# The first layer's gated embedding computed on raw fp32 weights, three chunks to a place

## What was changed

The projection and gate chunks of layer 0 are marked raw: no cast, no residual. Their products read the raw chunk and fp32 columns (`x_f`, `p_raw`) in one pass of 184 columns. The bank is read directly: ScalarE copies the projection out of it, VectorE scales the gate out of it. Ten chunks lie three to a triple (in the raw, high and low buffers), in four places. Casts before the gate stop at its first chunk; those of the next block start in the gate's loop at the fourth of ten turns, one a turn.

```diff
-            _stage(("proj", _l), [DT] * 2, _raw)
-            _stage(("gate", _l), [DT] * DT, _raw)
+            _stage(("proj", _l), [DT] * 2, True)
+            _stage(("gate", _l), [DT] * DT, True)
...
+N_GATE, N_IN2 = FIRST["proj", 0], FIRST["in", 2]
+GATE_TRIPLES = -(-(N_IN2 - N_GATE) // 3)
+def _turn(n):
+    if n < N_GATE:
+        return n - N_WIN
+    if n < N_IN2:
+        return N_GATE - N_WIN + (n - N_GATE) // 3
+    return N_GATE - N_WIN + GATE_TRIPLES + n - N_IN2
+def later(n, turns):
+    return max(k for k in range(n, N_ATTN + 1) if _turn(k) <= _turn(n) + turns)
...
-    return WIN_ORDER[(n - N_WIN) % RING_WIN]
+    return WIN_ORDER[_turn(n) % RING_WIN]
...
+    if N_GATE <= n < N_IN2:
+        return _triple(n), (n - N_GATE) % 3
...
-            return n + RING_WIN - 1
+            if n < N_WIN or later(n, RING_WIN - 1) >= N_ATTN:
+                return n + RING_WIN - 1
+            return later(n, RING_WIN - 1)
...
-            dst = x_f[:, m, 0:W] if nu == 5 else x_parts(nu, m)[0]
+            dst = x_f[:, m, 0:W] if nu in (3, 5) else x_parts(nu, m)[0]
...
             for m in range(DT):
                 n = n0 + 4 * m
                 for q in range(4):
-                    split_hi(act, ahead_of(n + q) - 2)
+                    split_hi(act, min(ahead_of(n + q) - 2, N_GATE - 1) if f == 1 else
+                             ahead_of(n + q) - 2)
...
+        def gate_block(pe, bank, n, b, x, first, last):
+            return pe.matmul(ps[:, bank, 0:W], raw_of(n)[:, b * P:(b + 1) * P], x, start=first,
+                             stop=last)
         def gate_pe(pe):
-            pe.wait_ge(p_lo_ready, 1)
+            pe.wait_ge(p_in[0], 16)
...
                 if m >= 4:
-                    pe.wait_ge(side_used, SIDE["proj", 0, m - 4] + 1)
+                    pe.wait_ge(ple_ready, m - 3)
...
-                pe.wait_ge(side_used, (SIDE["proj", 0, m + 4] if m < 4 else
-                                       SIDE["gate", 0, m - 4]) + 1)
+                if m < 4:
+                    pe.wait_ge(ple_ready, m + 5)
+                else:
+                    pe.wait_ge(z_ready, m - 3)
...
-                    mm = block(pe, WIN, m % 4, n0 + m, k, x_of(nu, k), k == 0, k == DT - 1)
+                    mm = gate_block(pe, m % 4, n0 + m, k, x_f[:, k, 0:W], k == 0, k == DT - 1)
...
         def gate_act(act):
-                side_copy(act, ("proj", 0, m), ps[:, m % 4, W:W2])
-                split_hi(act, n0 + 3 + m // 2)
+                act.copy(ple[:, m, :], ps[:, m % 4, 0:W]).then_inc(ple_ready, 1)
...
-                if m < DT:
-                    split_hi(act, ahead_of(n0 + m))
+                if m > 2:
+                    split_hi(act, N_IN2 + m - 3)
         def gate_dve(dve):
-            for m in range(DT):
-                side_add(dve, ("proj", 0, m), ps[:, m % 4, 0:W], ple[:, m, :])
-            split_lo(dve, n0 + LO_AHEAD_GATE - 1)
-            side_add(dve, ("gate", 0, 0), ps[:, 0, 0:W], g_win[0][:])
             norm_dve_end(dve, nu)
...
-                    if m > 0:
-                        if m > 1:
-                            dve.wait_ge(t_ready, m - 1)
-                        side_add(dve, ("gate", 0, m), ps[:, m % 4, 0:W], z)
-                    dve.tensor_tensor(z, z, inv_of(WIN), ALU.mult).then_inc(z_ready, 1)
+                    dve.wait_ge(chunk_done, n0 + m + 1)
+                    if m > 1:
+                        dve.wait_ge(t_ready, m - 1)
+                    dve.tensor_tensor(z, ps[:, m % 4, 0:W], inv_of(WIN), ALU.mult
+                                      ).then_inc(z_ready, 1)
...
-                split_lo(dve, n0 + m + LO_AHEAD_GATE)
+                if m > 2:
+                    split_lo(dve, N_IN2 + m - 3)
```

More of the change, by code:

```diff
@@ L178 @@
     SIDES += [("in", _f, u) for u in range(2 * FT)] + [("out", _f, m) for m in range(DT)]
-    if _f == 1:
-        SIDES += [("proj", 0, m) for m in range(DT)] + [("gate", 0, m) for m in range(DT)]
 SIDE = {key: i for i, key in enumerate(SIDES)}
@@ L316, in trunk @@
         p_raw = place("p_raw", (P, PT, W), F32, c)
-        pw = place("pw", (P, PT, W2), F32R, c)
+        c[0] += PT * W2 * 4
         assert own_at[0] <= c[0]
@@ L386, in trunk @@
         act_lo_ready = sem("act_lo_ready")
-        p_hi_ready = sem("p_hi_ready")
-        p_lo_ready = sem("p_lo_ready")
+        ple_ready = sem("ple_ready")
         proj_done = sem("proj_done")
@@ L565, in x_wait @@
         def x_wait(pe, nu, k):
-            pe.wait_ge(xh_ready if nu == 5 else xl_ready, nu * DT + k + 1)
+            if nu in (3, 5):
+                pe.wait_ge(xh_ready, nu * DT + k + 1)
+            else:
+                pe.wait_ge(xl_ready, (nu - (nu > 3)) * DT + k + 1)
         def norm_act_high(act, nu, m):
@@ L626, in norm_dve @@
         def norm_dve(dve, nu, m):
-            if nu != 5:
+            if nu not in (3, 5):
                 norm_dve_low(dve, nu, m)
@@ L695, in ffn_in_pe @@
                             if f == 2:
-                                pe.wait_ge(side_used, SIDE["gate", 0, 4 + bank] + 1)
+                                pe.wait_ge(z_ready, 4 + bank + 1)
                             elif bank in WO_BANK:
@@ L879, in ffn_out_act @@
                 norm_act(act, nu, m)
-                if f == 1 and m == DT // 2:
-                    act.wait_ge(p_in[0], 16)
-                    act.copy(pw[:, :, 0:W], p_raw[:]).then_inc(p_hi_ready, 1)
         def residual_dve(dve, key, f, m, bank, factor):
@@ L924, in gate_pe @@
                 if m >= 4:
-                    pe.wait_ge(side_used, SIDE["proj", 0, m - 4] + 1)
+                    pe.wait_ge(ple_ready, m - 3)
                 for e in range(PT):
-                    mm = block(pe, WIN, m % 4, n, m % 4 * PT + e, pw[:, e, :], e == 0,
-                               e == PT - 1)
+                    mm = gate_block(pe, m % 4, n, m % 4 * PT + e, p_raw[:, e, :], e == 0,
+                                    e == PT - 1)
                 mm.then_inc(chunk_done if m % 4 == 3 else proj_done, 1)
@@ L951, in gate_act @@
                     act.wait_ge(proj_done, m // 4 * 3 + m % 4 + 1)
-                side_copy(act, ("proj", 0, m), ps[:, m % 4, W:W2])
-                split_hi(act, n0 + 3 + m // 2)
[L955 to L959, removed]
+                act.copy(ple[:, m, :], ps[:, m % 4, 0:W]).then_inc(ple_ready, 1)
             norm_act_end(act, nu)
             for m in range(DT + 2):
-                if 0 < m < DT:
-                    side(m)
                 if 0 < m < DT + 1:
```

## The program it belongs to

```python
h = h + 0.5 * swiglu(rmsnorm(h, norm_gains[i, 2]), w_ffn_in[i, 1], w_ffn_out[i, 1])
gate = jax.nn.sigmoid(rmsnorm(h, norm_gains[i, 3]) @ w_ple_gate[i] + b_ple_gate[i])
h = h + gate * (p[i] @ w_ple_proj[i])
```

## Where the time went without the edit

| | |
|---|---|
| median of 3 runs | 1103.3 us |
| profiled execution | 1102.43 us |
| its span, slowest core | 1100.6 us |
| TensorE busy | 1053.9 us (96%) |
| VectorE busy | 536.4 us (49%) |
| ScalarE busy | 497.2 us (45%) |
| 737 to 764 us: TensorE, VectorE, ScalarE busy | 20.61, 24.16, 19.89 of 27 us |
| 778 to 820 us: the same | 42.00, 41.29, 30.38 of 42 us |

### Its profile

The page is one execution under the profiler, slowest core; times in us unless marked ns, Lnnn a source line. Parts: engine busy times, 40 slices in busy tenths (PEclk is TensorE's granted clock), DMA queues, the critical chain, the costliest instruction groups (busy, mean ns, idle before and its releaser), DMA issues.

```text
span 1100.6 us, 14859 instructions; the slowest of 8 cores (1084.1 to 1100.6 us)
## 1 busy us (share of the span) xinstructions
PE 1053.9 (96%) x5658; PEld 850.2 (77%) x5658; DVE 536.4 (49%) x1093; ACT 497.2 (45%) x938; POOL 213.5 (19%) x104
## 2 busy tenths in 40 slices
PE   7999999999999999989899999987999999999997
PEld 5788888888888888766798999987999996473332
DVE  5422222222211124878657997769899763141001
ACT  5422222222332243677557765567776562142101
POOL 0544444444444553233000000000000000000000
PEclk8999999999999999999999999998999999988887
DMA  8332333322234432332258875776687689998994
GB/s 223 116 95 96 96 96 96 96 72 67 87 86 106 128 117 81 106 104 75 85 173 251 275 249 149 218 244 194 195 256 216 181 237 318 325 327 268 331 321 171
DMA packets 58615, 190.64 MB, mean 173 GB/s; under 512 B 6960, under 2 KB 7856, under 8 KB 58544
## 3 DMA queue, kind: packets, MB, share of 16 engines
q1 hardware_dynamic: 56032, 184.41, 53.9%
q10 hardware_dynamic: 2512, 5.28, 1.7%
HBM read 189.40 MB, written 0.26 MB: 172 GB/s over the span
## 4 chain that ended last, share of the span: by engine, by line
PE 80%; DVE 9%; ACT 4%; DMA 3%; issue 2%; POOL 1%; SPq 0%; ACTq 0%; DVEq 0%
PE ps L512 17%; PE ps L520 12%; PE ps L519 11%; PE ps L524 11%; PE ps L1805 9%; PE ps L513 7%; DMA w_raw<-in_w 3%; PE ps L1542 2%; PE ps L1555 1%; PE ps L1117 1%; PE ps L1119 1%; PE ps L1118 1%; DVE w_lo L480 1%; PE ps L1014 1%; DVE neg_max L1307 1%
## 5 line engine op out<-in xcount | busy, mean ns | idle before, releaser
L475 ACT CAST w_hi<-w_raw 128x1024 fp32r<-128x1024 f32 (+2 forms) x262 | 244.3, 949 | 198.8 <-PE ps L524 183.5
L480 POOL TENSOR_TENSOR w_lo<-w_raw,w_hi 128x1024 fp32r<-128x1024 f32 (+2 forms) x96 | 211.9, 2219 | 322.2 <-ACT w_hi L475 322.2
L480 DVE TENSOR_TENSOR w_lo<-w_raw,w_hi 128x1024 fp32r<-128x1024 f32 (+2 forms) x166 | 177.4, 1091 | 6.4 <-ACT w_hi L475 6.0
L519 PE MATMUL ps<-x_hi,w_hi 128*128 128x512 f32 x416 | 166.8, 401 | 5.7 <-ACT w_hi L475 4.9
L520 PE MATMUL ps<-x_lo,w_hi 128*128 128x512 f32 x416 | 166.9, 401 | 0.0
L524 PE MATMUL ps<-x_hi,w_lo 128*128 128x512 f32 x416 | 162.1, 395 | 0.0
L512 PE MATMUL ps<-xw,w_hi 128*128 128x368 f32 x416 | 119.0, 362 | 5.9 <-DVE w_lo L480 3.2
L512 PE MATMUL ps<-xw_g,w_hi 128*128 128x368 f32 x352 | 101.8, 366 | 7.2 <-DVE w_lo L480 5.5
L513 PE MATMUL ps<-xw,w_lo 128*128 128x184 f32 x416 | 103.2, 248 | 0.0
L512 PE MATMUL ps<-act_w,w_hi 128*128 128x368 f32 x352 | 99.4, 359 | 1.6 <-DVE w_lo L480 1.5
L519 PEld LDWEIGHTS ps<-x_hi,w_hi 128*128 128x128 f32 x416 | 78.8, 189 | 27.8 <-ACT w_hi L475 5.1
(11 more groups left out here) (232 smaller groups left out, 1585.6 us busy)
## 6 DMA issues: line engine op xcount, KB each, us to landing
w_raw<-in_w SPq DMA_DIRECT2D x261, 512.0 KB, 5.5
w_raw<-in_w SPq DMA_DIRECT2D x48, 384.0 KB, 3.9
w_raw<-in_w SPq DMA_DIRECT2D x48, 320.0 KB, 3.2
w_spare<-in_w SPq DMA_DIRECT2D x21, 512.0 KB, 18.1
bias_a<-in_bias_a ACTq DMA_DIRECT2D x16, 192.0 KB, 4.9
h<-in_x ACTq DMA_DIRECT2D x4, 512.0 KB, 9.9
bias_b<-in_bias_b SPq DMA_DIRECT2D x1, 736.0 KB, 6.0
gate_row<-in_gate_row SPq DMA_DIRECT2D x2, 128.0 KB, 6.8
```

The source lines that it names most:

```text
L475: act.copy(w_buf[i][1][:, 0:size], w_buf[i][0][:, 0:size]).then_inc(hi_ready, 1)
L480: eng.tensor_tensor(w_buf[i][2][:, 0:size], w_buf[i][0][:, 0:size], w_buf[i][1][:, 0:size].bitcast(F32), ALU.subtract).then_inc(done, 1)
L519: pe.matmul(ps[:, bank, :], hi, x[0], start=first, stop=False)
```

## A guess before measuring

The prediction took VectorE, not TensorE, to bound the stretch; the norm's sum moves from 773.07 to near 760, 13 us, less one for the slow clock, giving 1091 us, range 1084 to 1099.

## On the chip

Change in run time: -1.5%.

The ratio of the changed kernel to the one before is 0.9854, 95% interval 0.9805 to 0.9903; the changed kernel's median is 1084.59 us (1078.52 to 1090.32). The forecast was 1091 from 1103.3, a ratio of 0.989. The median of before that stood beside it, 1132.93 us, holds executions in which a whole die ran at a low clock; the ratio leaves those out.

The account below looks back on a forecast made before the run.

Parts of the forecast that it names:

- The step that failed: Gate and projection blocks: plain fp32 goes from two passes to one, 0.19 us a block against 0.31, so TensorE does not limit.
- VectorE's loop: Gate's loop: VectorE bounds it at about 2.7 us a turn, last normalised row near 758, norm's sum near 760 us.
- The first scaling: Start of the gate's arithmetic on VectorE: moves from 744.6 to about 737 us.
- The gate's products: Gate on TensorE: can start about 5.3 us earlier, with no residual to wait for and no additions behind the projection.
- the first chunk: First chunk of the gate's products on TensorE: 1.4 us shorter.
- the step from the norm's sum to the scaling: Ahead of the gate's first scaling: ScalarE's table load comes about 1 us off the path.
- the slow clock after idle time: Taken off the gain of 13 us: one microsecond.
- The path to the other side: Gate chunks in triples hold the load queue, four times 5 us: 20 us added, 1110 us; slower by over 2%: 0.04.

## Afterwards

### Why the prediction came near in its sum although a step of it failed

**The main cause.** The stage from the first projection product to the next norm's sum went from 44.64 to 32.05 us because VectorE no longer stands ahead of TensorE. With the ten weight residuals of the gate alone left out of the kernel before, the stage took 37.5 us; with the next block's residuals one turn earlier 36.0; with the gate's side copies and bank additions left out as well 32.2 (33.2 on one of the eight cores), all with the old split products on TensorE. That is the change's 32.05 within 0.2 on most cores.

**What the 12.6 us are made of.** Before, TensorE stood idle for 9.8 us of the stage (waits of 0.55, 0.15, 3.21, 0.38 and 5.48 us). Its products need about 29.4 us at full clock: 16 projection and 24 early blocks at 0.28 us, and 18.2 us for the gate, as measured with the residuals left out. The other 5.5 us (44.64 - 9.8 - 29.4) go mostly to the clock: behind the two long waits, from 739.2 to 742.5 and from 764.4 to 769.6 us, the granted clock was 0.50, its lower level of 1.2 GHz, and 8.5 us at half the clock are about 4.3 us lost (an estimate). The last 1.2 us are not told apart. Now the idle time and the low clock are gone, and the products take 32.05 us. So 9.8 + 5.5 were gained and 2.65 paid.

**The step that failed: that plain fp32 is cheaper on TensorE, so that TensorE does not limit.** The prediction took a block of raw weights to cost 0.19 us, by dividing the stretch of the attention's output by 128 products. Those 128 records were 64 blocks. The products by line in the changed kernel (nanoseconds, first and last start) show the same count for the gate's 64 blocks:

```profile
L935 PE MATMUL ps<-x_f,w_raw x128: 319/319/319, 732.5 to 752.6; 128*128 128x184 f32 x128
L935 PE MATMUL ps<-p_raw,w_raw x32: 319/319/347, 727.5 to 732.4; 128*128 128x184 f32 x32
```

A block takes 20.1/64 = 0.31 us, against 18.2/64 = 0.28 us for the split form: plain fp32 made the gate 1.9 us longer on TensorE, and TensorE is now busy for 31.91 of the stage's 32.05 us. The Trainium skill, "FP8 and Floating Point Precision", section "TensorE Precision Notes", says that true fp32 takes four passes through the array; the trace agrees, since 0.314 us at 2.4 GHz are 754 cycles, 4.1 for each of 184 columns. Asking how many records one block makes would have shown this beforehand.

**Why the error did not show.** The forecast had VectorE's loop bound the stage, about 2.7 us a turn, with the last normalised row near 758 and the norm's sum near 760 us. The last row came at 758.48 and the sum started at 759.58. That it fits so well is in part luck. From the first scaling to the last row the loop took 20.65 us, near the forecast's 21, but 1.7 us of it were waits for the gate's products, which the forecast had as cheap and out of the way; with half of these products left out the same stretch took 18.8 us and the stage 29.0 to 29.5. So the loop was priced some 2 us too long and the products too short, and the two errors covered each other. TensorE came through with the gate at 752.67 and ended level with VectorE.

**Mis-sized terms.** The first scaling was to come 7.7 us earlier; counted from the first projection product it moved from 16.3 us (744.59 - 728.27) to 10.3 (737.83 - 727.53), 6.0 us. The gate's products started 4.25 us earlier, not 5.3, behind 5.0 us of projection; the first chunk, at 0.31 us a block, became 0.35 us shorter, not 1.4; the step from the norm's sum to the scaling gave 1.4, where about 1 was forecast. One microsecond was taken off for the slow clock after idle time; only 0.14 us of idle time were left to bring it, the stage ran at a granted clock of 1.00, and most of the 5.5 us beyond the idle time was won instead.

**The path to the other side did not open.** It was that the gate's chunks, three to a place, would hold up the queue for 20 us. The queue of the loads did wait for the gate's products, four times and 26.3 us together between 700 and 760 us, but TensorE had no wait for a weight chunk in the stage. With one chunk to a place again the stage was 32.06 us: the placement neither costs nor gives. Where ScalarE's casts stop does matter: with the casts ahead of the gate no longer held at the gate's first chunk, ScalarE waited 14.22 us for a chunk that had not landed, and the stage was 42.6 to 45.6 us.

**The total.** The forecast ratio of 0.989 is inside the measured interval, 0.9805 to 0.9903, near its upper end: 12.3 us were forecast, and 0.9854 is 16 us of 1103.3. The change is to be compared and not the time, for beside the later runs the kernel before took 1090 to 1091 us by itself.

A term that the forecast put at nothing is the stretch ahead of the stage, from the attention's last output product to the first projection product. On the shortest core it took 150.9 us in the kernel before and in each run with split gate chunks, and 149.8 in the changed kernel and in each run with raw ones; on the mean of the eight cores it fell from 152.5 to 150.8. The change takes vector work out of this stretch too: the low part of each normalised row (0.41 us) and the split of p. In the kernel before, on core 6, TensorE waits for a weight residual that stands right behind VectorE's part of that split:

```profile
708.50 0.54 DVE L913 TENSOR_TENSOR pw<-p_raw,pw 128x368 fp32r<-128x368 f32 x1
708.96 3.29 DVE L480 TENSOR_TENSOR w_lo<-w_raw,w_hi 128x640 fp32r<-128x640 f32 x4
```

```profile
709.83 0.44 PE L512 MATMUL ps<-act_w,w_hi 128*128 128x368 f32 x1 [0.27 <-DVE w_lo L480]
```

This wait, and one of 0.15 us at 684.52, stand on all eight cores of each run with split gate chunks and on none of a run with raw ones. That the vector work causes them is read from the order of the rows; no run leaves the split of p out alone. The raw form with one chunk to a place took 1074.88 us and the split form without residuals and additions 1077.35, with nearly equal stages; 1.8 of the 2.5 us between them lie in this same stretch (150.3 against 152.1 us on the mean of the cores). On the slower cores other waits lengthen it as well, and their cause stays open.

### What to carry to other kernels

When TensorE waits in a stage, count the vector work that stands ahead of each of its waits; a form that costs TensorE more per block (here 0.31 against 0.28 us) can still win if it removes that work. Before using a rate from another line, check how many records one block makes there. ScalarE should not be given a cast ahead of a load that may not have landed: here it sat 14.22 us before one, and everything queued behind it waited.

### What had not been expected of the hardware

A 128x128 block of plain fp32 weights on 184 columns takes two records and 0.31 us, more than the two rounded passes of 368 and 184 columns at 0.28 us. Short waits cost more than themselves: 9.8 us of idle time in the stage came with 5.5 us more, most of it at a granted clock of 0.50 behind the two longest waits (3.21 and 5.48 us), and both went together.
